# Two prompt tiles in the first FFN stage, and the weight conversions of the mixers moved to the five stages from the third on

## The edit

The first stage now holds tiles 0 and 1: each pair of weight pieces is used for both, in the order of `PAIR`, and all eight PSUM banks hold the first half of the down product, then the second. Tile 1 gets its buffers from the bias table, the P^T buffers and `stmp`, which the first stages do not use yet. There are 23 stages; stage 1 is tile 2, whose x is first loaded into a temporary buffer. The sample rows go with tile 4 instead of tile 0, so they are in stages 3, 11 and 21. Conversions start in stage 2: seven in each of stages 2 to 4, six in 5 and 6, every third gate instead of every fourth, then four or five in stages 7 to 14. The setup loads are spread: gains after the eighth write-back, tables in stage 1, bias in stage 2. The transposes for stage 1 are issued at write-back 26, where they were issued at 20. Both tiles of the pair are swapped out in stage 1.

```diff
+SAMP = 4
+
+
 class Stage:
 
 
-    def __init__(self, ph, t):
-        self.ph, self.t = ph, t
-        self.first, self.last, self.samp = t == 0, t == NPT - 1, t == 0
-        self.units = ["S", 1, 2, 3, 0] if self.samp else [0, 1, 2, 3]
-        self.n = 5 if self.samp else 4
+
+    def __init__(self, ph, tiles):
+        self.ph, self.t, self.tiles = ph, tiles[0], tiles
+        self.pair = len(tiles) == 2
+        self.first, self.last, self.samp = self.t == 0, self.t == NPT - 1, self.t == SAMP
+        self.units = ["S", 1, 2, 3, 0] if self.samp else list(range(4 * len(tiles)))
+        self.n = len(self.units)
+
+    def order(self, half):
+
+        return self.units[4:] + self.units[:4] if self.pair and half else self.units
 
 
 TILES = [(0, 1, 2, 3, 4, 5, 6, 7)]
@@ -122,8 +131,8 @@
 
     out = []
     for grp in TILES:
-        out += [Stage("F1", t) for t in grp] + [Stage("M", t) for t in grp]
-        out += [Stage("F2", t) for t in grp[-2:] + grp[:-2]]
+        out += [Stage("F1", grp[:2])] + [Stage("F1", (t,)) for t in grp[2:]] + [Stage("M", (t,)) for t in grp]
+        out += [Stage("F2", (t,)) for t in grp[-2:] + grp[:-2]]
...
+def pair_order():
+
+    first = [(fc, q) for q in range(2) for fc in range(LEAD)]
+    return first + [(fc, q) for fc in range(LEAD, 22) for q in range(2)]
+
+
+LEAD = 4
+PAIR = pair_order()
+PAIR_AT = {x: m for m, x in enumerate(PAIR)}
 BATCHES = [(0, 8), (8, 16), (16, 22)]
...
-PLAN = {1: 5, 2: 5, 3: 5, 4: 5, 5: 5, 6: 4, 7: 4, 8: 4, 9: 4, 10: 4, 11: 4, 12: 5, 13: 4, 14: 4, 15: 4}
-CONV_AT = [(k, 4 * n) for k in PLAN for n in range(PLAN[k])]
+PLAN = {2: 7, 3: 7, 4: 7, 5: 6, 6: 6, 7: 4, 8: 4, 9: 4, 10: 4, 11: 4, 12: 5, 13: 4, 14: 4}
+CONV_AT = [(k, 3 * n) for k in PLAN for n in range(PLAN[k])]
...
+        def hb_buf(u):
+            if u == "S":
+                return hbS[:, :]
+            return hb[:, u, :] if u < 4 else hbB[:, u - 4, :]
+
+        def h_of(k, u):
+
+            if u == "S":
+                return hTS[:, :, :]
+            return hTs[(k + u // 4) % 2][:, :, (u % 4) * 128:(u % 4 + 1) * 128]
+
+        def act_of(q, fc):
+
+            if q == 0:
+                return act[:, fc, :]
+            return actB[:, fc, :] if fc < 16 else actC[:, fc - 16, :]
 
         def rows(u):
...
+            def pair_gates():
+
+                for m, (fc, q) in enumerate(PAIR):
+                    if m in (0, LEAD):
+                        for u in range(4):
+                            w.wait_ge("hT", 0, 4 * q + u)
+                    sg = piece(0, fc // 2 * 2)
+                    if m >= 4:
+                        w.wait_ge("silu", 0, m - 4)
+                    fm_group(0, sg, fc % 2, hTs[q], 2 * (m % 4)).then_inc(S["gate"], up("gate", 0, m))
+                    su = piece(0, fc // 2 * 2 + 1)
+                    if m >= 4:
+                        w.wait_ge("act", 0, m - 4)
+                    fm_group(0, su, fc % 2, hTs[q], 2 * (m % 4) + 1).then_inc(S["up"], up("up", 0, m))
+
             def ffn(k):
...
+                if st.pair:
+                    if half:
+                        w.wait_ge("ym", k, 0, (u + 4) % 8)
+                    else:
+                        m = 40 + ((u + 4) % 8) // 2
+                        w.wait_ge("act" if u % 2 else "silu", k, m)
...
+            def pair(k):
+                for m, (fc, q) in enumerate(PAIR):
+                    w.wait_ge("gate", k, m)
+                    if m >= 2:
+                        w.wait_ge("act", k, m - 2)
+                    e.activation(out=sgt[:, m % 2, :], in_=bank(k, 2 * (m % 4)), func=AF.Silu).then_inc(
+                        S["silu"], up("silu", k, m))
+                    if 28 <= m < 32:
+                        prenorm_sq(k + 1, m - 28, junk)
+                    elif m == 36:
+                        prenorm_scale(k + 1)
+                post_sq(k)
 
...
-                if k == 0:
+                w.wait_ge("gbl")
+                if st.pair:
+                    for u in SCHED[k + 1].units:
+                        w.wait_ge("hb", k + 1, u)
+                    w.wait_ge("up", k, 43)
+                if k == 1:
...
+            def pair(k):
+                for m, (fc, q) in enumerate(PAIR):
+                    w.wait_ge("silu", k, m)
+                    w.wait_ge("up", k, m)
+                    e.tensor_tensor(out=act_of(q, fc), in0=bank(k, 2 * (m % 4) + 1), in1=sgt[:, m % 2, :],
+                                    op=ALU.mult).then_inc(S["act"], up("act", k, m))
+                    if m == 32:
+                        prenorm_rstd(k + 1)
+                prenorm_gain(k + 1)
+                post_gain(k)
+
...
-                    x_load(1)
+                    t = SCHED[1].t
+                    e.dma_start(out=xtmp, in_=xp[t * TT:(t + 1) * TT, :].rearrange("(tt p) d -> p tt d", p=128)).then_inc(
+                        S["xt"], up("xt", by=16))
...
+            for tt in range(4):
+                e.dma_start(out=xbuf[:, 1, tt, :], in_=xp[TT + tt * 128:TT + (tt + 1) * 128, :]).then_inc(
+                    S["xi%d" % (4 + tt)], up("xi%d" % (4 + tt), 0, by=16))
...
-                    if k == 0 and i == 2:
+                    if k == 0 and i == 8:
+                        gain_loads()
+                    if k == 0 and i == 24:
                         first_loads()
-                    if k == 0 and i == 22:
+                    if k == 1 and i == 10:
+                        table_loads()
+                    if k == 1 and i == 24:
                         table_out()
                     if k and i in (10, 11, 12, 13):
-                        swap_out(k - 1, i - 10)
+                        swap_out(k - 1, i - 10, 1 if k == 1 else 0)
                     if k and i in (15, 17, 19, 21):
-                        swap_in(k - 1, (i - 15) // 2)
-                    if k == 1 and i == 12:
+                        swap_in(k - 1, (i - 15) // 2, 1 if k == 1 else 0)
+                    if k == 1 and i in (14, 16, 18, 20):
+                        swap_out(k - 1, (i - 14) // 2)
+                    if k == 1 and i in (23, 25, 26, 27):
+                        swap_in(k - 1, (23, 25, 26, 27).index(i))
+                    if k == 2 and i == 12:
                         bias_loads()
                     if k == 0:
                         write_back(i)
                     else:
                         ring_load(k, i)
-                    if i == (20 if k == 0 else 26):
```

More of the change, by code:

```diff
@@ L133, in holder, with follower @@
 def holder(k):
-    done = [i for i in range(k) if SCHED[i].t % 2 == SCHED[k].t % 2]
+    done = [i for i in range(k) if SCHED[i].pair or SCHED[i].t % 2 == SCHED[k].t % 2]
     return done[-1] if done else None
-def follower(k):
-    after = [i for i in range(k + 1, len(SCHED)) if SCHED[i].t % 2 == SCHED[k].t % 2]
-    return after[0] if after and SCHED[after[0]].t != SCHED[k].t else None
+def follower(k, q=0):
+    t = SCHED[k].tiles[q]
+    after = [i for i in range(k + 1, len(SCHED)) if SCHED[i].t % 2 == t % 2]
+    return after[0] if after and SCHED[after[0]].t != t else None
 def fresh(k):
-    return all(s.t != SCHED[k].t for s in SCHED[:k])
+    return all(SCHED[k].t not in s.tiles for s in SCHED[:k])
+def pair_order():
[4 more added lines that the diff above has]
+PAIR_AT = {x: m for m, x in enumerate(PAIR)}
 BATCHES = [(0, 8), (8, 16), (16, 22)]
@@ L373, in earlier @@
         def earlier(k, u):
-            done = [i for i in range(k) if SCHED[i].t == SCHED[k].t]
+            done = [i for i in range(k) if SCHED[k].t in SCHED[i].tiles]
             return done[-1] if done else None
@@ L402, in npt @@
         def npt(k):
-            return 3 if SCHED[k].samp else 5
+            return 3 if SCHED[k].samp or SCHED[k].first else 5
         def pt_buf(k, i):
@@ L496, in begin @@
                 half, u = b // 4, b % 4
+                if SCHED[k - 1].pair:
+                    w.wait_ge("ym", k - 1, 1, b ^ 4)
+                    return
                 w.wait_ge("ym", k - 1, half, u)
@@ L591, in ffn @@
                     for half, fcs in down_parts(j):
-                        for u in st.units:
+                        for u in st.order(half):
                             b = post_bank(half, u)
@@ L599, in ffn @@
                                     lhsT = actS[:, fc, :]
+                                elif st.pair:
+                                    w.wait_ge("act", k, PAIR_AT[fc, u // 4])
+                                    lhsT = act_of(u // 4, fc)[:, (u % 4) * 128:(u % 4 + 1) * 128]
                                 else:
@@ L614, in down_bank @@
                 st = SCHED[k]
-                if half == 0 and u == "S":
+                if st.pair:
+                    if half:
+                        w.wait_ge("ym", k, 0, (u + 4) % 8)
+                    else:
+                        m = 40 + ((u + 4) % 8) // 2
+                        w.wait_ge("act" if u % 2 else "silu", k, m)
+                elif half == 0 and u == "S":
```

(46 more changed lines are left out.)

172 lines of the change are left out of this document (98 added, 74 removed).

## What the kernel has to compute

```python
def swiglu(x, w_gate, w_up, w_down):
    return (jax.nn.silu(x @ w_gate) * (x @ w_up)) @ w_down

def layer_forward(x, mixer, norm_g, f1_g, f1_u, f1_d, w_in, ln_g, ln_b,
                  w_ba, w_bg, w_o, f2_g, f2_u, f2_d):
    x = x + 0.5 * rms_norm(swiglu(rms_norm(x, norm_g[0]), f1_g, f1_u, f1_d), norm_g[1])
    h = rms_norm(x, norm_g[2])
    q, k, v, u, gv, ga, gb = jnp.split(h @ w_in, SPLIT_POINTS, axis=-1)
    u = jax.nn.gelu(u, approximate=False)
    vn = layer_norm(jax.nn.gelu(gv, approximate=False), ln_g, ln_b)
    attn, gm, state = mixer(q, k, v, u, vn)
    merged = jax.nn.sigmoid(ga) * (attn @ w_ba) + jax.nn.sigmoid(gb) * (gm @ w_bg)
    x = x + rms_norm(merged @ w_o, norm_g[3])
    x = x + 0.5 * rms_norm(swiglu(rms_norm(x, norm_g[4]), f2_g, f2_u, f2_d), norm_g[5])
    return x, state
```

## Where the time went without the edit

| what | us |
|---|---|
| median of three runs | 3169.01 |
| lowest of them | 3161.28 |
| the profiled execution's own time | 3156.65 |
| its span (slowest core) | 3155.1 |
| spans of the eight cores | 3131.3 to 3155.1 |
| PE busy | 2967.9 (94%) |
| DVE busy | 1383.4 (44%) |
| ACT busy | 1001.5 (32%) |
| POOL busy | 388.6 (12%) |

### Its profile

How to read it: one execution, slowest core, us unless ns; L and a number is a source line. 1 busy time by engine, 2 the same in 40 slices (tenths; PEclk the granted TensorE clock), 3 DMA queues, 4 the chain that set the end, 5 groups by cost and what they waited for, 6 DMA issues and landing times.

```text
span 3155.1 us, 48183 instructions; the slowest of 8 cores (3131.3 to 3155.1 us)
## 1 busy us (share of the span) xinstructions
PE 2967.9 (94%) x16050; PEld 1359.1 (43%) x16050; DVE 1383.4 (44%) x2469; ACT 1001.5 (32%) x2014; POOL 388.6 (12%) x421
## 2 busy tenths in 40 slices
PE   3789999999999989999999989999999999999997
PEld 1334444444444444444444434444444444444443
DVE  1213323322332566767767676676332222332322
ACT  2211222222122452644636353454222212222211
POOL 1111000000000012224131322313000000000000
PEclk9899999999999999999999999999999999999998
DMA  9999789789878748897979799797665655665753
GB/s 172 208 217 231 207 222 234 206 213 231 228 197 229 209 132 177 213 234 197 248 180 260 169 237 210 199 217 171 178 217 160 206 170 181 205 220 165 219 178 114
DMA packets 523343, 635.74 MB, mean 201 GB/s; under 512 B 312752, under 2 KB 398368, under 8 KB 523104
## 3 DMA queue, kind: packets, MB, share of 16 engines
q1 hardware_dynamic: 414640, 549.17, 62.6%
q0 software_dynamic: 108464, 83.50, 17.5%
HBM read 552.95 MB, written 98.49 MB: 206 GB/s over the span
## 4 chain that ended last, share of the span: by engine, by line
PE 72%; SPq 8%; DMA 7%; DVE 6%; issue 3%; POOL 2%; ACT 1%; DVEq 0%; POOLq 0%; ACTq 0%
PE ps L544 43%; PE ps L603 18%; PE ps L860 4%; SPq L1647 3%; PE ps L823 3%; SPq L1638 2%; PE ps L770 1%; DMA stmp<-stmp 1%; DMA ring<-f1u 1%; DVE bnst L1298 1%; DMA PT<-Pb 1%; DMA ring<-wsc 1%; POOL bufD L1457 1%; SPq L1619 1%; POOL bufABC L1462 1%
## 5 line engine op out<-in xcount | busy, mean ns | idle before, releaser
L544 PE MATMUL ps<-hT,ring 128*128 128x512 bf16 x7744 | 1729.5, 381 | 78.9 <-DVE hT L1111 44.1
L544 PEld LDWEIGHTS ps<-hT,ring 128*128 128x128 bf16 x7744 | 743.1, 98 | 963.6 <-issue 114.3
L603 PE MATMUL ps<-ring,bufABC 128*128 128x512 bf16 x2816 | 616.5, 380 | 0.7 <-DMA ring<-wsc 0.7
L1200 DVE TENSOR_TENSOR bufABC<-ps,sgt 128x512 bf16<-128x512 f32 x352 | 242.6, 691 | 844.5 <-PE ps L544 816.7
L944 ACT ACTIVATE sgt<-ps 128x512 f32<-128x512 f32 x352 | 209.7, 596 | 951.9 <-PE ps L544 945.2
L603 PEld LDWEIGHTS ps<-ring,bufABC 128*128 128x128 bf16 x2816 | 273.9, 98 | 339.8 <-issue 15.0
L927 ACT ACTIVATE Pb<-ps 128x512 bf16<-128x512 f32 (+1 forms) x198 | 118.2, 597 | 768.7 <-PE ps L603 510.4
L1233 DVE TENSOR_TENSOR ps<-ps,biasT 128x1024 f32<-128x1024 f32 (+2 forms) x136 | 161.3, 1186 | 85.3 <-PE ps L667 80.8
L1128 DVE TENSOR_TENSOR bufD<-ps,gb 128x512 f32<-128x512 f32 x64 | 44.2, 691 | 313.6 <-ACT Pb L927 312.1
L1235 DVE TENSOR_REDUCE smax<-ps 128x4 f32<-128x1024 f32 (+2 forms) x136 | 160.6, 1181 | 14.4 <-DVE ps L1233 0.5
L1111 DVE TENSOR_TENSOR hT<-hT,gcol 128x1024 bf16<-128x1024 bf16 x96 | 120.1, 1297 | 72.0 <-DMA hT<-gvbuf 71.3
(11 more groups left out here) (176 smaller groups left out, 1958.4 us busy)
## 6 DMA issues: line engine op xcount, KB each, us to landing
ring<-wsc SPq DMA_DIRECT2D x759, 512.0 KB, 5.1
xsc<-xbuf SPq DMA_DIRECT2D x56, 512.0 KB, 10.5
wsc<-ring SPq DMA_DIRECT2D x33, 512.0 KB, 8.0
xbuf<-xsc SPq DMA_DIRECT2D x32, 512.0 KB, 7.3
yp<-xbuf POOLq DMA_DIRECT2D x32, 512.0 KB, 6.7
xbuf<-xp SPq DMA_DIRECT2D x28, 512.0 KB, 11.2
xbuf<-xsc POOLq DMA_DIRECT2D x6, 2048.0 KB, 12.5
wsc<-win POOLq DMA_DIRECT2D x17, 512.0 KB, 17.2
```

The source lines that it names most:

```text
L544: ins = e.matmul(out=bank(k, b), lhsT=ring[:, slot, kc * 256 + lc * 128:kc * 256 + (lc + 1) * 128], rhs=rhs[:, kc, :], start=(kc == 0), st ...
L603: ins = e.matmul(out=bank(k, b)[0:rows(u), :], lhsT=lhsT, rhs=ring[:, sd, at + i * 512:at + (i + 1) * 512], start=(fc == 0), stop=(fc == 21))
L1200: e.tensor_tensor(out=act[:, fc, :], in0=bank(k, (fc % 2) * 2 + 1), in1=sgt[:, fc % 2, :], op=ALU.mult).then_inc(S["act"], up("act", k, fc))
```

## Timing with the edit

Faster: a run takes 0.81% less time than it did.

The changed kernel takes 3141.39 us (median of six runs). Against the kernel before, on the same chips, the ratio is 0.9919, 95% interval [0.9894, 0.9944]: about 26 us less, 18 to 34. In some executions, of any of these kernels, the cores of a die run at a lower clock; they are left out of every ratio and stage time here. The gain is clear of noise and within 2%. The forecast was 3132 us, a gain of 34 to 37 us.

What follows compares the result with a forecast made beforehand. The tensor engine was taken to bound nearly the whole kernel, except the first two stages, which wait for weights. Gain 50 - 10 - 2 - 4 = 34 us: 3169 to 3135, set at 3132 us for run scatter, between 3110 and 3160.

Steps and rivals of the forecast that it cites:

- Pure work of 265 us in the first two stages, so 50 us to be had: First two stages: 2 x 114 + 26 + 11 = 265 us of work against 315.5 taken; about 50 us waits and slow clock.
- The sample was put at 26 us: Sample's matmuls, 15.8 us small ones plus some 10 us of size 128x512; moved to a full stage and paid in full.
- The pair waits 8 to 10 us: Pair stage: about 228 us plus 8 to 10 us of waits at first pieces and between the down product's halves.
- The head grows by 2 us: Head, 44.1 us before: loses the sample but gains 2 MB of tile 1 ahead of its transposes; +2 us.
- More conversions cost a few us, 4 in the sum: FFN stages with two more conversions: a few us for the higher DMA share, entered as 4 us in the sum.
- mean DMA share of a stage: FFN stages: two more conversions raise the share from 0.85 to about 0.95, under the first stage's 1.11.
- The strongest counter-case of the prediction: Five stages with six or seven conversions: ring loads fall behind, each takes 128.8 us, costing 74 us; the end is 3209 us.
- The second stage was treated as one of the two to be cured: Second stage, 128.8 us: counted with the first as waiting for weight pieces, within the about 50 us of waits and slow clock.
- The sum: Whole kernel: 50 - 10 - 2 - 4 = 34 us kept, from 3169 to 3135 us, then put at 3132.

## Afterwards

### Why the prediction was right in its direction and too high in its gain

**What made the kernel faster.** The main cause is that each weight piece of the first stage now serves two tiles: the stage is filled with matmuls, 228.0 of its 233.7 us, where it had waited for its 33 f32 weight pieces. In the kernel before it took 185.0 us with the sample rows in it, and 181.5 us with them moved to another tile, so it was limited by the arrival of the pieces and hardly by what it computed. Tile 0 took these 185.0 us, and a tile alone takes 114.0 us. Of the two, 21.5 us (sample) and 2.6 us (setup) are work that only moved to later stages. The pair itself won 185.0 + 114.0 - 21.5 - 2.6 - 233.7 = 41.2 us. They were idle time and slow clock: in the first stage the granted clock was 0.91 and the tensor engine was busy 150.5 of 186.7 us on one core, and with the pair the clock is 0.99 and it is busy 233.4 of 239.6 us. The second stage of the kernel before took 128.4 us, 14.4 more than a tile alone: about 7 us of matmuls for the bias tables and about 7 us of a wait beside the loads of these tables. Both moved one tile later with the tables, where the stage takes 129.9 us; nothing of them was won. (The wait needs conversions beside it: in the kernel before with none in that stage it took 122.6 us. Stage times here are medians over the cores.)

The matmuls between the waits also ran slower, so that waits were paid twice: 150.5 us busy for some 138 us of work at full clock (114.0 + 21.5 + 2.6). In the kernel before, the tensor engine waited 5.0 us up to 76.9 and 11.1 us up to 95.6 us, and the stretch around the second wait has a granted clock of 0.67, between the low level of 1.2 GHz and the full 2.4:

```profile
80.00:100.00 20.00, 8.89 (x60) 3.97 (x59) 1.78 (x3) 1.32 (x3) 5.24 (x6) 0.67 1.15 209
```

The Trainium skill, in "TensorE: Matmul & The Clock Gate", section "HAM oscillation — how this bites in real kernels", says that a loop whose compute for each slice is shorter than the DMA wait for the next falls back to the low clock again and again, and that more compute for each slice keeps the array warm. By that rule the pair should bring the clock back, and the traces agree: 0.91 to 0.99. Only the longest waits here are such a case, 5 to 11 us against the 3.5 us of a tile's matmuls on one piece.

**What took part of it back.** From 41.2 us: 5.1 us in the head (43.4 to 48.5), and 10.1 us in three of the five stages with six or seven conversions: 1.5 in the one with the bias tables (128.4 to 129.9), 3.2 in that of tile 5 (117.2 against 114.0) and 5.4 in that of tile 7 (119.4). 41.2 - 5.1 - 10.1 = 26.0 us, the difference of the first FFNs by stage. That this is just the 26 us of the ratio (0.9919) is in part chance: in the same profiled executions the mixers took 8 us more, the last down matmul of the median core came 20 us earlier (3131.8 to 3111.5), and the interval is 18 to 34 us.

**Point by point.**

- *Pure work of 265 us in the first two stages, so 50 us to be had.* Right in size: the work is 228.0 + 21.5 + 7 + 2.6 = 259 us, and 313.4 - 259 is 54. The sample was put at 26 us and costs 21.5 in a full stage. But 7 of the 54 us are the wait beside the bias loads in the second stage, which the pair does not touch.
- *The pair waits 8 to 10 us.* It waits 5.7. After it and the sample's true price, 48 us were left where 40 had been counted, with the 7 us of the bias stage among them.
- *The head grows by 2 us.* It grew by 5.1. The reason given, 2 MB of x ahead of the transposes, is the one the runs show: with these loads issued behind them the first matmul came at 40.9 us. But hardly anything was won by it, since the tensor engine then waited for the second tile after 16 us of matmuls, and the pair took 239 us. The price was mis-sized, and putting the loads later did not avoid it.
- *More conversions cost a few us, 4 in the sum.* This is the step that failed. They cost 10.1 us here, and in the kernel before the new plan of conversions, alone, made the kernel slower by 0.63% [0.44, 0.83]: the stages of tiles 2, 3, 4 and 6 took 122.2, 117.8, 120.9 and 119.1 us in place of 114.0, 24.0 us more in all, against 5.8 us won in the stage that was left free. The prediction reasoned from the mean DMA share of a stage: 0.95 lies under the 1.11 that the first stage had borne. But the first stage did not bear 1.11: it was the one that waited. With seven conversions a stage the share was 0.92 to 1.01 and the ring loads came late, up to 6.3 us at a time. What decided was a collision that a mean does not show. With five conversions, every fourth gate, next to none was in flight when the transposes for the next tile were issued, and the four took 5.3 to 6.3 us on SyncE's queue. With seven, every third gate, two or more were in flight, the transposes took 8.8 to 12.5 us, and the ring loads behind them on that queue came late. In the changed kernel the stage of tile 5 shows the same: transposes of 9.1 us and 117.2 us with seven conversions, 5.5 us and 114.7 us with six. That is read from the traces; moving the last conversions away from the transposes alone was not tried, and the 5.4 us in the stage of tile 7 come before its transposes. The strongest counter-case of the prediction, that each of five stages would take 128.8 us, named late ring loads and had them too large: 24.0 us, and not 74.
- *The second stage was treated as one of the two to be cured.* It was not. Its 7 us of wait went with the bias loads to the next stage and are in the 50 us that were to be had. The new second stage is short because it has no conversions, and not because it follows the pair. With six of its conversions put back in the changed kernel it took 132.2 us instead of 116.6 (its transposes took 15.3 us on one core in place of 5.3, and a ring load behind them came 14.1 us late), the stage behind it 7 us more, and all but about 6 us of the gain was gone (ratio 0.9982 [0.9962, 1.0001]). Both swaps of the pair fall into this stage, and the denser plan is the price of keeping it free.
- *The sum.* 34 us were forecast and 26 came. More was to be had than counted (8 us), against 3 us in the head, 6 us for conversions and 7 us of the bias stage's wait: errors to both sides, and that the forecast lies within 10 us of the measured time is in part luck.
- *A rival that the prediction did not name: the setup loads, moved off the write-backs' queue, made the gain.* Spread out in the kernel before, they left the first stage at 183.5 us; those still in the first stage of the changed kernel, a quarter of the issuing time, put back to their old place left the pair at 234.9 us. So their order made little. That the gain is the pair's own is shown by what is left when this, the moved sample (the kernel got 18 us slower by it alone) and the new plan (20 us slower) are taken out, and by the waits that are gone; the pair with the old plan in full was not run.

**What stays open.** Why the stage of tile 7 is 4 to 5 us too long with five conversions as with six. In the kernel before, with the new plan, it is the stage of tile 6 that took 119.1 us, and that of tile 7, with four conversions, 114.0: so it is not the tile, but these conversions or their spacing. The mixers took 8 us more in the changed kernel's profiled execution; among runs of the kernel before without a change to them, or with only the plan of conversions changed, they took 1152, 1156 and 1159 us, and with only its start changed the changed kernel took 1154 us in them, so most of it is no larger than that spread. Two or three us may belong to the first mixer stage, which took 139.0 and 140.3 us where it ran with three buffers.

### What to carry to other kernels

When a stage waits for weights, give each piece more work: here the time of the stage was then set by the matmuls, and the clock came back as well, from 0.91 to 0.99. Before that, look at what was hidden in the wait (here 21.5 us of sample rows, nearly free in the old first stage), because it must be paid once the wait is gone. And background transfers that are pushed together have to be priced stage by stage, by whether the loads in front still land in time; a mean DMA share under 1, or under that of a stage which itself waits, is no proof of room. Look also at what shares a queue with the loads: here four transposes that took twice as long held up the loads behind them.

### What the runs showed that was not expected

- A DMA share near 1 tells little by itself. In the changed kernel the stretch from 837 to 857 us shows 1.03 and 1.07 and no wait, and the one from 951 to 961 us the same share with the tensor engine idle for 2.8 of 10 us. First the former, then the latter:

```profile
837.00:847.00 10.00, 10.00 (x48) 4.57 (x47) 2.08 (x3) 1.79 (x3) 0.84 (x1) 1.00 1.03 257
847.00:857.00 10.00, 10.00 (x48) 4.50 (x47) 2.08 (x3) 3.98 (x7) 0.00 (x0) 1.00 1.07 260
951.00:961.00 10.00, 7.19 (x33) 3.06 (x32) 1.38 (x2) 1.79 (x3) 0.70 (x1) 1.00 1.03 223
```

- Four transposes of 128 rows took 12.0 us on SyncE's queue at the start of the kernel before. In the changed kernel they took 26.6 us behind 2 MB of x (20.84 to 47.4 us), and 17.0 us with these loads issued after them; the next four, when the loads had landed, took 5.3 us. First the kernel before, then the changed one (start us, length, instruction):

```profile
28.05 12.00 SPq L1638 DMA_TRANSPOSE hT<-gvbuf  x4
14.30 6.43 SPq L1687 DMA_DIRECT2D xbuf<-xp  x4
20.84 26.59 SPq L1802 DMA_TRANSPOSE hT<-gvbuf  x4
47.52 5.34 SPq L1802 DMA_TRANSPOSE hT<-stmp  x4
```

- The Trainium skill, in "DMA: Bandwidth & Descriptors", section "Issuing engines are not separate DMA queues", says that transfers started by different engines run on the same 16 DMA engines and interleave. The runs agree: GpSimd's conversions and SyncE's ring loads are on different queues, and still, with seven conversions a stage, four transposes on SyncE's queue took 8.8 to 12.5 us in place of 5.3 to 6.3, and ring loads came late by up to 6.3 us.
- The sample's 352 matmuls of 32 columns and 44 of 512 columns lengthened a full stage by 21.5 us. With 216 ns for each of the 44 (114.0 us for 528 such matmuls), 34 ns are left for each small one, although each comes with a weight load of its own.
